# Mixture of experts: the vector engine takes the low parts of an expert's output ahead of the next gate slot's split

### What does this kernel compute?

```python
def swiglu(t, w_gate, w_up, w_down):
    return (jax.nn.silu(t @ w_gate) * (t @ w_up)) @ w_down

def moe_swiglu(t, router, w_gate, w_up, w_down):
    ...                       # top 2 of 8 experts per token
    out = jnp.zeros_like(t)
    for e in range(N_EXPERTS):
        out = out + combine[:, e:e + 1].astype(t.dtype) * swiglu(t, w_gate[e], w_up[e], w_down[e])
    return out
```

### What does the change do?

In VectorE's loop, `expert_out(e - 1)` moves from behind the split of gate slot q + 2 to ahead of it. It now follows the split of down slot q - 1. The order on the other engines is the same.

```diff
                     if q >= 1:
                         hidden_low(q - 1)
                         moe_lo("down", q - 1)
-                    if q + 2 < QN:
-                        moe_lo("gate", q + 2)
                     if e and j == 1:
                         expert_out(e - 1)
                     if q + 2 < QN:
+                        moe_lo("gate", q + 2)
                         moe_lo("up", q + 2)
```

### What does the profiler show before the change?

One profiled execution on the slowest core, in us unless ns is written; L12 is line 12 of the kernel. 1 busy time (PEld: TensorE's weight loads), 2 busy tenths in 40 slices (PEclk: granted clock), 3 DMA queues, 4 the chain that ended last, 5 costly groups with the idle time before them and its releaser, 6 DMA issues.

```text
span 2104.1 us, 27884 instructions
## 1 busy us (share of the span) xinstructions
PE 1905.7 (91%) x11188; PEld 1658.9 (79%) x11190; DVE 1456.0 (69%) x1465; ACT 1128.6 (54%) x1158; POOL 32.9 (2%) x84
## 2 busy tenths in 40 slices
PE   5856996999897779999999999999999997899897
PEld 5745886999795768888788888878888786888887
DVE  3368643454546368888888888888888886495484
ACT  3333222333345257776767667677776775455553
POOL 0010000000002000000000000000000000000010
PEclk9877988999999889999999999999999999899999
DMA  7200013455340159888989889898888986234330
GB/s 300 81 0 1 1 41 120 161 180 182 119 180 21 41 230 367 345 345 347 362 325 372 341 345 357 338 361 352 344 346 347 363 352 274 93 128 140 121 121 40
DMA packets 63775, 467.43 MB, mean 222 GB/s; under 512 B 7200, under 2 KB 7328, under 8 KB 7328
## 3 DMA queue, kind: packets, MB, share of 16 engines
q1 hardware_dynamic: 63648, 465.66, 56.8%
HBM read 464.58 MB, written 1.05 MB: 221 GB/s over the span
## 4 chain that ended last, share of the span: by engine, by line
PE 83%; DVE 9%; ACT 4%; issue 3%; DMA 1%; POOL 0%; SPq 0%; DVEq 0%; ACTq 0%
PE bank L508 81%; PE bank L518 2%; DVE squares L1647 1%; DVE split_ring L1661 1%; DMA weight_ring<-w_dram 1%; ACT arena L1208 1%; ACT moe_pair_high L1208 1%; ACT split_ring L1208 1%; DVE ycat L1645 1%; ACT L1208 0%; DVE expert_out_low L2130 0%; DVE arena L1697 0%; ACT squares L1208 0%; DVE arena L1698 0%; DVE arena L1701 0%
## 5 line engine op out<-in xcount | busy, mean ns | idle before, releaser
L2105 DVE TENSOR_TENSOR moe_pair_low<-weight_ring,moe_pair_high 128x2048 fp32r<-128x2048 f32 x225 | 507.0, 2287 | 19.6 <-ACT moe_pair_high L1208 19.1
L1208 ACT ACTIVATE moe_pair_high<-weight_ring 128x2048 fp32r<-128x2048 f32 x225 | 426.6, 1917 | 30.7 <-DMA weight_ring<-w_dram 29.5
L508 PE MATMUL bank<-operand_high,split_ring 128*128 128x256 f32 x2000 | 398.5, 290 | 26.5 <-DVE operand_low L1668 22.2
L1208 ACT ACTIVATE arena<-bank 128x256 f32<-128x256 f32 (+3 forms) x264 | 122.1, 470 | 525.8 <-PE bank L508 502.5
L508 PE MATMUL bank<-moe_pair_high,operand_high 128*128 128x512 f32 x896 | 353.7, 395 | 8.8 <-DVE operand_low L2112 7.7
L508 PEld LDWEIGHTS bank<-operand_high,split_ring 128*128 128x128 f32 x2000 | 330.3, 197 | 29.9 <-issue 24.7
L508 PE MATMUL bank<-moe_pair_high,operand_low 128*128 128x512 f32 x896 | 352.5, 393 | 0.0
L508 PE MATMUL bank<-moe_pair_low,operand_high 128*128 128x512 f32 x896 | 350.1, 391 | 0.0
L1661 DVE TENSOR_TENSOR split_ring<-weight_ring,split_ring 128x2048 fp32r<-128x2048 f32 x78 | 178.5, 2291 | 228.4 <-ACT split_ring L1208 228.2
L508 PE MATMUL bank<-operand_low,split_ring 128*128 128x256 f32 x896 | 258.5, 289 | 0.0
L1208 ACT ACTIVATE split_ring<-weight_ring 128x2048 fp32r<-128x2048 f32 x78 | 148.8, 1910 | 159.9 <-PE bank L508 159.1
(11 more groups left out here) (274 smaller groups left out, 2654.4 us busy)
## 6 DMA issues: line engine op xcount, KB each, us to landing
weight_ring<-w_dram SPq DMA_DIRECT2D x381, 1024.0 KB, 6.9
arena<-w_dram SPq DMA_DIRECT2D x55, 1024.0 KB, 4.8
constants<-const_dram SPq DMA_DIRECT2D x1, 3124.0 KB, 17.8
parameters<-param_dram SPq DMA_DIRECT2D x1, 2896.5 KB, 24.2
hT<-x_dram SPq DMA_DIRECT2D x1, 1024.0 KB, 4.9
out_dram<-squares SPq DMA_DIRECT2D x1, 1024.0 KB, 3.9
constants<-const_dram SPq DMA_DIRECT2D x1, 128.0 KB, 4.7
parameters<-param_dram SPq DMA_DIRECT2D x1, 54.5 KB, 4.5
```

The source lines that it names most:

```text
L508: return pe.matmul(out, lhsT, rhs, start=start, stop=stop, skip_group_check=True)
L1208: return act.activation(out, in_, f, **kw)
L2105: tt(low_, raw_, high_.bitcast(F32), ALU.subtract).then_inc(moe_split, 1)
```

### How fast was the old version?

| | before |
|---|---|
| median of 3 runs | 2100.47 us (2099.73 to 2104.43) |
| profiled execution: its time / its span | 2105.92 us / 2104.1 us |
| TensorE matmuls busy | 1905.7 us (91%) |
| VectorE busy | 1456.0 us (69%) |
| ScalarE busy | 1128.6 us (54%) |
| HBM over the span | 221 GB/s |
| HBM in slices 17 to 33 of 40 (about 840 to 1740 us) | 325 to 372 GB/s, DMA share 0.8 to 0.9 |
| chain of waits | TensorE 83%, VectorE 9%, ScalarE 4% |

### Faster or slower?

Run time stayed within half a per cent, down by 0.47%.

| | before | after |
|---|---|---|
| median of 13 runs each, run side by side | 2104.43 us (2097.56 to 2106.2) | 2094.93 us (2086.9 to 2096.45) |
| ratio, 95% interval | | 0.9953 (0.994 to 0.9967) |
| profiled execution: its time / its span | 2105.92 / 2104.1 us | 2087.01 / 2085.2 us |
| TensorE matmuls busy | 1905.7 us | 1894.4 us |
| VectorE, ScalarE busy | 1456.0, 1128.6 us | 1455.5, 1129.7 us |

What follows compares the result with a forecast made beforehand. TensorE was taken to set the pace in the experts; removing seven waits of 1.15 us, 8.0 us in all, from 2100.47 us, with no work added or removed, gave 2092.5 us, range 2090 to 2097.

Steps and rivals of the forecast that it cites:

- The bound: In the experts, 800 to 1765 us, TensorE sets the pace; 8.0 of its 9.7 us of waits are for the output read.
- The place: At a change of expert, the read fits VectorE's 1.28 us idle time; gate split 0.2 us later, up split 0.5 us early.
- The size: At seven changes of expert, TensorE's wait of 1.15 us for banks 4 and 5 goes: 8.0 us in all.
- The stream: Weight stream, about 350 GB/s, up to 0.9 DMA share: 8 of about 965 us asks under 1% more, so gain stays.
- The other side: Stream nearer its limit, later gate split makes TensorE wait: gain lost, 2102 us; chances within 0.2% 0.12, slower 0.03.
- The one wait of 1.7 us: TensorE's single 1.7 us wait for a split `down` slot, cited as support for it having to wait for slots.

### Why was the prediction right, and which term was too small?

The main cause of the gain is that TensorE no longer waits, at each of seven changes of expert, for VectorE to read the finished output out of banks 4 and 5. By the traces that took 1.41 us from each, 9.9 us of 2104, and the runs measured a ratio of 0.9953 (0.994 to 0.9967).

- **The bound.** The prediction said that TensorE sets the pace in the experts, and that 8.0 of its 9.7 us of waits there are for this read. Right: the seven waits are gone from the trace after, and the time from one expert to the next fell from 126.38 to 124.97 us. When only TensorE's first `down` of each next expert was made to wait again, VectorE's new order kept, the kernel took 2113.82 us, 1.005 times the one before. With both reads moved behind the up slot's split, and that split as early as in the change, it took 2130.32 us, 1.0119 times the one before. So the gain is the freed banks, not the earlier splits.
- **The place.** It said that the read fits into 1.28 us of VectorE's idle time and delays the gate split by 0.2 us, with the up split done by 1032.6 and 0.5 us to spare. The trace after, shifted by the 10.22 us by which it runs earlier there, has the read from 1026.54 to 1027.95, the gate split at 1027.92, later by 0.02 us, and the up split done at 1032.41; TensorE wanted it 0.6 us later. That margin is real and small: with the read one split further forward, ahead of the down slot's, TensorE waited 0.4 us for the up split at each change, and an expert took 125.60 us against 124.97.
- **The size: the mis-sized term.** The sum was 7 x 1.15 = 8.0 us, the idle time in the trace's row. The traces show 7 x 1.41 = 9.9 us; the interval of the runs, 6.9 to 12.6 us, holds both. The idle time in a row is counted from the drawn end of the work before it. The two turns (128x128 matmuls that turn the hidden part) ahead of the wait are drawn 0.38 us long, but in the trace after `down` starts 0.13 us behind their start: 0.38 - 0.13 = 0.25 us of each wait is hidden under their drawn length, and 1.15 + 0.25 = 1.40. Start to start, the two rows stand 1.52 us apart before and 0.13 us after. The Trainium skill says why such an end is to be doubted (Perfetto Trace Analysis, Tensor Engine Instruction): the profiler estimates when a matmul ends from its size and does not observe it. The trace agrees: rows of 0.38 us that the next one overlaps by 0.25 us. Other waits put the missing part at a fixed size and not a share. With half the read behind the gate split, with the read ahead of the down slot's split, and with TensorE's wait put back, rows of 0.49, 0.40 and 2.03 us cost 0.70, 0.63 and, where the clock did not fall, 2.33 us an expert. With both reads behind the up split, rows of 3.35 us cost 3.58 us after the fall of the clock is taken off. That is 0.2 to 0.3 us more each time; 1.23 times the row, the ratio of 1.41 to 1.15, would be 2.50 and 4.12 us for the two longest.
- **The stream.** It expected the weight stream, with a DMA share of up to 0.9, to bear a stage that is 1% shorter. It did: no new wait of TensorE appeared. The margin did shrink a little: ScalarE's idle time ahead of its copies of gate and up slots, nearly all of it waits for the weight transfers, rose from 30.7 to 34.4 us.
- **The other side.** A stream near its limit with later splits, 2102 us, did not happen. The one wait of 1.7 us that was given as a sign of it is no sign: it stands at the end of the last expert, for the last down slot's split, in both kernels, and the trace before shows no wait for a transfer there: ScalarE starts that slot's high parts 0.27 us behind its copy of the hidden part.
- **The predicted 2092.5 us** was reckoned from 2100.47 us, the median of three runs; thirteen gave 2104.43. The measured 2094.93 us lies 2.4 us above it: the base was 4.0 us low, and the gain, 9.5 us between the medians, 1.5 us low. The two errors partly cancelled in the predicted time, which is luck.

How clean the reading is: VectorE's and ScalarE's busy times are unchanged within 1.1 us, so neither engine's work was sped up. Between the two profiled executions 9.0 of the 18.9 us of difference is not the change at all. Most of it lies in the first 300 us, where the granted clock averaged 0.86 before and 0.89 after and the same instructions run 7.5 us earlier at the end (a block of 144 matmuls starts at 310.73 us before and at 303.19 after).

### What carries over to other kernels?

When one engine must read an accumulator before another may overwrite it, look at what stands ahead of that read in the reader's order, and whether the reader idles there: work with a later deadline goes behind it. Then count the deadlines of what is pushed back, as here they leave 0.6 us, and one place further forward the next one is missed. The Trainium skill advises to rotate independent groups of matmuls through different banks, so that reading one overlaps the next group's matmuls (Perfetto Trace Analysis, Matmuls); no run here shows it. By its program this kernel always adds up in banks 4 and 5, while banks 6 and 7 carry other work only in the turns with j = 3, 4 and 8, none of them at the change of expert. So rotation looks possible and is not ruled out; the order of the reader got 1.41 us an expert without it.

### What did the runs show of the hardware?

A wait of TensorE can cost more than its length, and not always. Waits of 3.35 us, with both reads behind the up slot's split, were followed by a fall of the granted clock at six of seven changes of expert: to 0.69 over the next 4.8 us at one, where the 36 matmuls that follow took 9.96 us instead of 8.61, and to 0.50, 1.2 GHz throughout, over the next 5 us at another, where they took 11.44. Behind waits of 2.0 us, with only TensorE's wait put back, it fell to 0.66 at every other change of expert, 10.19 us instead of 8.63, and stayed at 1.00 at the ones between. In the kernel before, whose waits are 1.15 us, the experts all took 126.4 us and the granted clock averaged 1.00 from 795 to 1700 us, so the change bought no clock back. The Trainium skill describes such a fall (TensorE: Matmul & The Clock Gate, HAM oscillation): a wait between bursts of matmuls can put the array back to half rate, and the next burst starts slow. The traces agree for waits of 2.0 and 3.35 us, and show that the same wait, repeated, may or may not do it.
